# A decoder layer streamed by SyncE: ScalarE sends every other two-piece load of the feed-forward weights

### What is the reference?

```python
def swiglu_ffn(x, w_gate_up, w_down):
    g, u = jnp.split(x @ w_gate_up, 2, axis=-1)
    return (jax.nn.silu(g) * u) @ w_down

y = swa_sink_attention(x, a_w_in[0], a_sinks[0], a_w_out[0])
x = layer_norm(DEEPNORM_ALPHA * x + y, ln_g[0, 0], ln_b[0, 0])
x = layer_norm(DEEPNORM_ALPHA * x + swiglu_ffn(x, ffn_w_gate_up[0], ffn_w_down[0]), ln_g[0, 1], ln_b[0, 1])
```

### What was edited?

Loads that have two pieces, an odd number, and begin behind stream piece 43 (the last gate/up piece of the first feed-forward chunk) are sent by ScalarE, on its own queue: loads 23, 25 up to 79, 29 of them. SyncE sends all others. The waits ahead of each load and its size and place are as they were. ScalarE sends at the top of each chunk, ahead of `gu_evac(c)`, those of its loads whose predecessor by two is at most the load that ends chunk c's gate/up pieces.

```diff
+    SENT_BY_ACT = [n for n, load in enumerate(LOADS) if load.count == 2 and n % 2 and load.first > O_END + 8]
...
+        def send(engine, n):
+
+            load = LOADS[n]
+            last = load.first + load.count - 1
+            if last == RAW - 1:
+
+                engine.wait_ge(w_used, KV_END + 1)
+            if last >= RAW:
+                engine.wait_ge(w_used, last - RAW + 1)
+            if landed_before(n) >= 0:
+                place, count = ARRIVED[landed_before(n)]
+                engine.wait_ge(raw_in[place], count)
+            at = load.first % RAW * PIECE_COLS
+            engine.dma_start(ring[:, at:at + AT[n + 1] - AT[n]], source(n)).then_inc(raw_in[load.first % RAW], 16)
+
         @block.sync
         def _(sp):
             sp.dma_start(head[:, :], head_rows).then_inc(head_in, 16)
             sp.dma_start(xh, x_halo).then_inc(xh_in, 16)
-            for n, load in enumerate(LOADS):
...
+            for n in range(len(LOADS)):
+                if n not in SENT_BY_ACT:
+                    send(sp, n)
...
             deviation(0)
+            sent = 0
             for c in range(FF_CHUNKS):
+                for n in SENT_BY_ACT[sent:]:
+                    if landed_before(n) <= LOAD_OF[GU_END[c]]:
+                        send(act, n)
+                        sent += 1
                 gu_evac(c)
                 silu(c)
```

### What did one profiled run look like?

The page is one execution under the profiler, slowest core; times in us unless marked ns, Lnnn a source line. Parts: engine busy times, 40 slices in busy tenths (PEclk is TensorE's granted clock), DMA queues, the critical chain, the costliest instruction groups (busy, mean ns, idle before and its releaser), DMA issues.

```text
span 532.1 us, 4188 instructions; the slowest of 8 cores (528.7 to 532.1 us)
## 1 busy us (share of the span) xinstructions
PE 394.0 (74%) x1824; PEld 146.0 (27%) x1824; DVE 35.8 (7%) x115; ACT 32.2 (6%) x81; POOL 23.8 (4%) x42
## 2 busy tenths in 40 slices
PE   5799989976788685786767677666767675686765
PEld 1343434522222331321312223212213122132221
DVE  2001223104000000000000000000000000000003
ACT  0000223300010000000000000000000000000010
POOL 6820000000000000000000000000000000000000
PEclk9999999998988989978898979899888989998999
DMA  8999999999999999999999999999999999999994
GB/s 247 331 344 342 345 347 336 344 347 344 344 339 349 342 341 352 337 346 342 344 341 347 345 342 344 336 345 347 349 340 347 340 350 329 347 341 355 340 337 145
DMA packets 13993, 178.66 MB, mean 336 GB/s; under 512 B 1556, under 2 KB 1812, under 8 KB 3096
## 3 DMA queue, kind: packets, MB, share of 16 engines
q1 hardware_dynamic: 13824, 178.32, 97.5%
q10 hardware_dynamic: 152, 0.08, 0.1%
HBM read 177.87 MB, written 0.52 MB: 335 GB/s over the span
## 4 chain that ended last, share of the span: by engine, by line
DMA 96%; PE 1%; DVE 1%; issue 0%; SPq 0%; DVEq 0%
DMA raw<-in_w_rows 96%; PE ps L605 1%; PE ps L617 0%; DVE y_row L551 0%; DVE y_row L538 0%; SPq L281 0%; PE ps L705 0%; DVEq L135 0%; SPq L271 0%; SPq L270 0%; DVE stats L483 0%; DVE meanvar L486 0%; SPq L283 0%; DVE stats L472 0%; DVE rstd L492 0%
## 5 line engine op out<-in xcount | busy, mean ns | idle before, releaser
L595 PE MATMUL ps<-raw,x1t 128*64 128x512 f32 x704 | 187.0, 680 | 80.6 <-DMA raw<-in_w_rows 79.8
L595 PEld LDWEIGHTS ps<-raw,x1t 128*64 128x64 f32 x704 | 55.6, 154 | 204.5 <-issue 116.5
L605 PE MATMUL ps<-raw,hm 128*64 128x384 f32 (+2 forms) x480 | 78.6, 470 | 31.1 <-DMA raw<-in_w_rows 31.0
L605 PEld LDWEIGHTS ps<-raw,hm 128*64 128x64 f32 x480 | 33.2, 140 | 82.0 <-issue 63.4
L605 PE MATMUL ps<-raw,o_cols 128*64 128x512 f32 x128 | 30.0, 599 | 4.1 <-DMA raw<-in_w_rows 4.1
L516 DVE TENSOR_TENSOR hm<-sg,ps 128x256 f32<-128x256 f32 x11 | 4.6, 422 | 371.0 <-ACT sg L379 371.0
L595 PE MATMUL ps<-raw,head 128*64 128x512 f32 x128 | 29.4, 598 | 0.0
L372 ACT ACTIVATE gu_rows<-ps 128x512 f32<-128x512 f32 x11 | 6.6, 597 | 327.7 <-PE ps L595 327.7
L312 POOL TENSOR_SCALAR bias<-head 64x192 f32<-64x192 f32 x32 | 21.9, 685 | 6.2 <-DMA head<-in_head 3.6
L580 PE MATMUL ps<-raw 128*128 128x512 f32 x32 | 16.6, 668 | 5.5 <-DMA raw<-in_w_rows 5.5
L605 PEld LDWEIGHTS ps<-raw,o_cols 128*64 128x64 f32 x128 | 8.9, 136 | 20.3 <-issue 16.9
(11 more groups left out here) (77 smaller groups left out, 106.1 us busy)
## 6 DMA issues: line engine op xcount, KB each, us to landing
raw<-in_w_rows SPq DMA_DIRECT2D x80, 2048.0 KB, 12.1
raw<-in_w_rows SPq DMA_DIRECT2D x4, 1024.0 KB, 10.8
raw<-in_w_rows SPq DMA_DIRECT2D x4, 512.0 KB, 11.5
raw<-in_w_rows SPq DMA_DIRECT2D x2, 768.0 KB, 12.0
raw<-in_x_halo SPq DMA_DIRECT2D x1, 1024.0 KB, 8.7
head<-in_head SPq DMA_DIRECT2D x1, 632.0 KB, 5.6
raw<-in_w_rows SPq DMA_DIRECT2D x2, 256.0 KB, 11.7
out_rows<-y_row SPq DMA_DIRECT2D x1, 256.0 KB, 2.1
```

Source lines behind the costliest of these rows:

```text
L595: step = nc.tensor.matmul(ps[half(h), bank, :], lhs(piece.part, b), slot[:, columns(2 * b + h)], start=first, stop=last)
L605: step = nc.tensor.matmul(ps[half(h), bank, 0:width], lhs, slot[:, cols], start=first, stop=last)
```

### What were the times without the change?

| what | value |
| --- | --- |
| median of 3 runs | 532.9 us (532.59 to 533.41) |
| profiled execution: its own time, span of the slowest core | 533.88 us, 532.1 us |
| spans of the 8 cores | 528.7 to 532.1 us |
| busy: PE, DVE, ACT, POOL | 394.0, 35.8, 32.2, 23.8 us |
| chain that ended last: weight loads | 96% of the span |
| DMA: bytes, mean rate over the span | 178.66 MB, 336 GB/s |
| copy of the gate/up sums, SiLU (ACT, one) | 597 ns, 384 ns |

### Did it help?

Slower: a run takes 1.3% more time than it did.

The changed kernel takes 540.73 us (median, 536.98 to 543.3 us), the kernel before 532.95 us (532.58 to 533.41 us). The ratio is 1.0133, with a 95% interval of 1.0107 to 1.0158: 1.3% slower. The runs also lie further apart than before, over 6.3 us where it was 0.8 us.

The account below looks back on a forecast made before the run. The prediction took the weight stream at 344 GB/s as the bound. It summed 0 from removed work, 0 from ScalarE's sends and some tenths of a microsecond from uneven landings to 533.3 us, range 530.5 to 541.

Parts of the forecast that it names:

- likeliest case: Whole kernel: the split removes no bytes and no wait, so 533.3 us; within 0.2% had a chance of 0.42.
- rival: DMA engines finish unevenly, the cushion is used up, 29 load pairs each idle some engines 0.3 us: 542 us; slower 0.40.
- uneven landings: Loads on the two queues landing unevenly were put at some tenths of a microsecond in the sum.
- cushion: ScalarE's hold, 2.7 us behind the even load's landing, spreads the two load chains apart and leaves 1 to 2 us.
- bound by the weight stream: From 300 to 500 us the DMA engines are always busy at 344 GB/s; TensorE works 68 to 69 us in 100.
- The gap of a queue: Between a landing and the first byte of that queue's next load: estimated at 1.3 us from a 256 KB store.
- the rate would stay at 344 GB/s: With loads alternating between two queues, neighbours overlap but bytes per microsecond stay the same, 344 GB/s.
- neither the sender nor the sharing of the engines costs much: ScalarE's sends add 0 to the sum, and DMA engines alternating between two queues keep their bytes per microsecond.

### Why the likeliest case missed and its rival came close

The prediction took no change as its likeliest case, 533.3 us with a chance of 0.42, against 0.40 for slower. The measured time was 540.7 us, just inside the stated range of 530.5 to 541 us, at the end that had been drawn out towards the rival. That rival, its strongest, was that uneven landings would use up the cushion between the queues (the time by which one queue's load outlasts the other's silence) and leave DMA engines idle, at 542 us.

**The main cause.** With two loads in flight and two senders, each queue has one load in flight, and the queue moves nothing between that load's last byte and the first byte of its next. In the meantime the DMA engines live on the other queue's load alone. The sends of the two engines are no longer spaced evenly: nine in ten stand 3.8 to 8.5 us behind the one before, where one sender had 5.3 to 6.9 us. On the slowest core the rate falls from 345 to 339 GB/s once the second sender joins. What shows it is the run with two queues and three loads in flight: 0.9997 (0.9986 to 1.0007) times the kernel before, where the same program with two in flight had 1.0129 (1.0079 to 1.0178); in both, ScalarE sends ahead of SiLU and not behind it. One queue gained only 0.1% from the third load, and two in flight on one queue, all sent by ScalarE, lost only 0.3%. So it takes both: two queues, and only two loads in flight in all.

**That the stretch is bound by the weight stream: right.** The DMA engines stayed busy for 0.99 to 1.00 of it. TensorE's granted clock was 0.83 of full speed in the slowest core's stretch from 150 to 500 us, where it had been 0.92, and that was no cause: the two-queue kernel with three loads in flight had 0.85 on its slowest core and lost nothing.

**The gap of a queue, estimated at 1.3 us: too small.** It was taken from a small store, at its issue-to-landing time less its bytes. In the trace of the changed kernel's slowest core SyncE's queue was through with the last packet of a load at 262.15 us; the next load was sent at 263.25 us, behind the landing, and its first packet started at 265.76 us: 3.6 us of silence. The shortest silence on that core from 235 to 300 us is 2.2 us (237.37 to 239.53 us); over all cores and both queues, from 150 to 500 us, the shortest is 2.0 us and the median 4.3 us, in which a wait behind the other queue's load may be included. The Trainium skill, page "DMA: Bandwidth & Descriptors", section "Anatomy of one DMA — SWDGE (gpsimd) path", gives a DMA started by GpSimd a fixed cost of about 2 us, most of it the receipt of the last bytes; the shortest silence here, 2.2 us, is of that size, while in the load just told the part from the send to the first packet, 2.5 us, is the longer one.

**The cushion of 1 to 2 us: this step failed.** It was argued that ScalarE, held in each chunk until 2.7 us behind the landing of SyncE's load, would spread the two chains of loads and leave a reserve. The 2.7 us also rest on a misread row: the 3.48 us of down matmuls are one down piece (12 matmuls), not two, so the sum is 3.48 + 0.59 + 0.38 = 4.5 us. Either way SiLU is mostly done before the next landing of ScalarE's own, about 6 us behind SyncE's: of ScalarE's 232 sends on the eight cores 13 came 0.3 us or more late, the latest by 2.2 us, and on one core none. So the wait spread nothing; the sends bunched instead, and with the wait taken out the loss was the same (1.0129).

**That the rate would stay at 344 GB/s in the likeliest case: wrong.** It fell to between 339 and 343 GB/s on the eight cores. The term of the sum that was mis-sized is that of the uneven landings: put at some tenths of a microsecond, where the kernel lost 7.8 us. The rival had the direction and nearly the size, 9 us for 7.8 us, but not the form, and so its size is in part luck. It priced idle DMA engines, 0.3 us for each of 29 pairs of loads. Idle time per DMA engine did not grow over the cores of the changed kernel (2.2 us of 350 before and after); the packets of 16 KB grew from 757 to 764 ns. The trace of a version without the SiLU wait has both: packets of 773 ns where its own first stretch, with one sender, has 764 ns, and 5 to 6 us of idle DMA engines on its two slowest cores against 2.0 to 2.8 us on the others.

**That neither the sender nor the sharing of the engines costs much: right.** With all loads on ScalarE's queue the kernel took 1.0034 times as long (1.0009 to 1.006). Part of that may be a single late send: ScalarE sent an early load up to 3.6 us behind its landing, since it waited for its copy of the first chunk's gate/up sums. Two queues at work at once move 344 to 345 GB/s when three loads are in flight. The Trainium skill, page "DMA: Bandwidth & Descriptors", section "Issuing engines are not separate DMA queues", says that transfers started by different engines end up on the same 16 DMA engines and interleave there, and that several starters save only their own starting time. The runs agree that there is nothing to gain: the best two-queue time is 0.1% above its one-queue control.

**What stays open.** Why the shortage shows mostly as longer packets, and hardly as idle DMA engines, was not isolated. A kernel that handed over only after every sixth load took 1.0113 times as long (1.0098 to 1.0128), where 0.2 to 0.6% of loss was expected. On one core the rate fell to between 180 and 229 GB/s for 3 us at a hand-over; in the mean over cores and hand-overs it was 323 GB/s from 8 to 12 us behind the new sender's first send and 333 to 334 GB/s from 20 to 28 us, and 342 GB/s or more otherwise. So a single hand-over out of an even stream costs about 0.5 us (an estimate from these rates), while in the changed kernel, which hands over at each of 58 loads, it is 7.8 / 58 = 0.13 us. Why the costs don't add up from one hand-over to the next is open too. A kernel that gave ScalarE its loads in pairs took 1.0165 times as long, but 27 of its 240 ScalarE sends were held behind a copy, so it can't settle this. Since three loads in flight end both, gaps and long packets, the cause is tied to how little work is queued, and no run goes further than that.

### What carries over to other kernels?

If a stream keeps two transfers in flight on one queue, dealing them to two queues leaves one on each, and each queue falls silent between its transfers, here for 2 to 5 us. Split it only with one more transfer in flight, and don't expect more than the one-queue time where the DMA engines are busy already: here the two-queue kernel with three loads in flight took 534.53 us and the one-queue kernel 534.06 us. Look at the spacing of the sends before the median time to landing: that median moved by 0.1 us here while the kernel lost 7.8 us.

### What did the runs show of the hardware that was not expected?

- A shortage of queued work can show as longer packets at a DMA share of 0.99 to 1.00, not as idle time: 757 to 764 ns in the changed kernel, and 764 to 773 ns within the version without the SiLU wait. A busy share near 1 does not prove that the stream is at its limit. Hold the packets of one run against each other: in the stretch with one sender, the same in each version, they took from 756 to 767 ns in different runs.
- Handing the stream over between senders disturbs it for two flights of a load: the rate was 323 GB/s from 8 to 12 us behind the hand-over, 333 to 334 GB/s from 20 to 28 us, and back at 342 GB/s from 28 us on. In blocks of six loads this cost 1.1%, nearly as much as alternating.
- The slowest core suffers more than the mean. From the profile before to the six executions of the changed kernel the mean span of the cores grew by 4.1 us and that of the slowest by 6.4 us. In the changed kernel's executions the cores lie 4.6 to 9.2 us apart, where they lay 3.4 us apart in the profile before.
